# A two-layer hybrid block and a Conformer block: another opening for the first two weight chunks

**Trace summary.** One profiled execution on the slowest core, in us unless ns is written; L12 is line 12 of the kernel. 1 busy time (PEld: TensorE's weight loads), 2 busy tenths in 40 slices (PEclk: granted clock), 3 DMA queues, 4 the chain that ended last, 5 costly groups with the idle time before them and its releaser, 6 DMA issues.

```text
span 2626.0 us, 30302 instructions
## 1 busy us (share of the span) xinstructions
PE 2528.4 (96%) x11686; PEld 1999.7 (76%) x11686; DVE 1060.3 (40%) x1579; ACT 710.4 (27%) x912; POOL 1007.6 (38%) x327
## 2 busy tenths in 40 slices
PE   7998999989999999989999999999999888999998
PEld 5866787668788888658888888888888656888886
DVE  5473724648422315965223111422311466522301
ACT  2333223322222122242222222222122353222221
POOL 3421243213344343124444444444434565444442
PEclk9999999999999999999999999999999889999999
DMA  3321122202222222512222233322224001222222
GB/s 137 112 81 65 63 102 101 72 34 81 96 96 96 79 98 100 143 52 96 96 96 81 99 108 127 130 96 96 79 97 161 33 1 49 97 96 96 81 99 76
DMA packets 42033, 235.83 MB, mean 90 GB/s; under 512 B 5344, under 2 KB 5344, under 8 KB 21472
## 3 DMA queue, kind: packets, MB, share of 16 engines
q1 hardware_dynamic: 41808, 232.60, 25.7%
q10 hardware_dynamic: 144, 2.10, 0.2%
HBM read 222.86 MB, written 6.29 MB: 87 GB/s over the span
## 4 chain that ended last, share of the span: by engine, by line
PE 89%; DVE 6%; issue 3%; ACT 2%; POOL 0%; SPq 0%; DMA 0%; DVEq 0%; ACTq 0%; POOLq 0%
PE ps L1372 27%; PE ps L1374 26%; PE ps L1373 26%; PE ps L1724 2%; PE ps L1646 1%; PE ps L1735 1%; PE ps L1608 1%; PE ps L1579 1%; PE ps L1615 1%; PE ps L1710 1%; PE ps L1558 1%; PE ps L1386 1%; PE ps L1567 1%; DVE small L1089 1%; DVE score L1083 0%
## 5 line engine op out<-in xcount | busy, mean ns | idle before, releaser
L489 POOL TENSOR_TENSOR w_lo<-raw,w_hi 128x2048 fp32r<-128x2048 f32 (+1 forms) x212 | 901.6, 4253 | 1430.5 <-ACT w_hi L598 1430.5
L1372 PE MATMUL ps<-x_hi,w_hi 128*128 128x512 f32 x2048 | 809.3, 395 | 20.6 <-DVE x_lo L875 18.1
L1374 PE MATMUL ps<-x_hi,w_lo 128*128 128x512 f32 x2048 | 800.1, 391 | 0.0
L1373 PE MATMUL ps<-x_lo,w_hi 128*128 128x512 f32 x2048 | 799.4, 390 | 0.0
L598 ACT ACTIVATE w_hi<-raw 128x2048 fp32r<-128x2048 f32 (+1 forms) x220 | 385.3, 1751 | 350.8 <-PE ps L1374 343.4
L1372 PEld LDWEIGHTS ps<-x_hi,w_hi 128*128 128x128 f32 x2048 | 385.8, 188 | 112.3 <-issue 29.3
L1374 PEld LDWEIGHTS ps<-x_hi,w_lo 128*128 128x128 f32 x2048 | 385.8, 188 | 81.5
L1373 PEld LDWEIGHTS ps<-x_lo,w_hi 128*128 128x128 f32 x2048 | 386.3, 189 | 77.4
L985 DVE TENSOR_TENSOR tmp<-ps,rms_b 128x512 f32<-128x512 f32 x88 | 60.9, 692 | 589.2 <-PE ps L1374 578.6
L1372 PE MATMUL ps<-hid_hi,w_hi 128*128 128x512 f32 x704 | 278.1, 395 | 0.0
L1374 PE MATMUL ps<-hid_hi,w_lo 128*128 128x512 f32 x704 | 278.1, 395 | 0.0
(11 more groups left out here) (200 smaller groups left out, 2471.6 us busy)
## 6 DMA issues: line engine op xcount, KB each, us to landing
raw<-in_w_up SPq DMA_DIRECT2D x88, 1024.0 KB, 4.9
raw<-in_w_down SPq DMA_DIRECT2D x64, 704.0 KB, 4.1
raw<-in_w_feat SPq DMA_DIRECT2D x24, 1024.0 KB, 4.9
raw<-in_w_pw SPq DMA_DIRECT2D x12, 1024.0 KB, 5.1
raw<-in_w_tok SPq DMA_DIRECT2D x8, 1024.0 KB, 4.9
raw<-in_w_out SPq DMA_DIRECT2D x8, 1024.0 KB, 4.9
shifted<-conv_in SPq DMA_DIRECT2D x80, 67.5 KB, 2.1
bias<-in_bias_t SPq DMA_DIRECT2D x8, 512.0 KB, 6.0
```

The source lines that it names most:

```text
L489: nc.gpsimd.tensor_tensor(w_lo[:, s, 0:w], raw[:, s, 0:w], w_hi[:, s, 0:w].bitcast(f32), ALU.subtract).then_inc(lo_ready, 1)
L1372: nc.tensor.matmul(out, hi, src_hi, start=start, stop=False, skip_group_check=True)
L1373: nc.tensor.matmul(out, hi, src_lo, start=False, stop=False, skip_group_check=True)
L1374: return nc.tensor.matmul(out, lo, src_hi, start=False, stop=stop, skip_group_check=True)
```

**Old kernel.**

| | before |
|---|---|
| median of 3 runs | 2628.47 us (2627.49 to 2636.64) |
| the profiled execution's own time | 2627.77 us |
| its span in the profile | 2626.0 us |
| PE busy | 2528.4 us (96%) |
| DVE busy | 1060.3 us (40%) |
| POOL busy | 1007.6 us (38%) |
| ACT busy | 710.4 us (27%) |
| chain that ended last | PE 89%, DVE 6%, issue 3%, ACT 2% |

**Task.**

```python
def rms_norm(x, gain=None):
    y = xf * lax.rsqrt(jnp.mean(xf * xf, axis=-1, keepdims=True) + EPS)
    ...
def hybrid_layer(x, norm_gain, w_in, w_out, rel_bias, cos, sin):
    hn = rms_norm(x, norm_gain)
    proj = hn @ w_in.astype(hn.dtype)          # 1024 -> 4096
    aq, ak, av, ag, rq, rk, rv, rg = jnp.split(proj, cuts, axis=-1)
    ...
def reference(...):
    x = first_block(x, positions, norm_gain, w_in, w_out, rel_bias, final_gain)
    return second_block(x, ...)
```

**Change tried.** The first chunk is loaded in two halves with semaphores of their own, the x tiles two by two, the gains of the first norm ahead and the other vectors behind. ScalarE rounds x (with the gain as its scale) as well as the first two chunks, and squares x afterwards. VectorE makes the low parts of x and of the first two chunks, and adds the squares after them. GpSimd begins with the third chunk, once the squares are summed; ScalarE rounds that chunk ahead of the norm's root. TensorE first multiplies constants 16 times, takes the first chunk's products in another order, and makes the norm's sums and rows inside the second chunk.

```diff
--- before.py
+++ after.py
@@ -109,6 +109,8 @@
         return self.fori.__exit__(*error)
 
 
+WARM_PRODUCTS = 16
+HEAD_ORDER = [(0, 0), (1, 0), (0, 1), (1, 1)] + [(k, t) for k in range(2, KD) for t in range(2)]
 ATT_UNITS = ATT_PAIRS * ST
 RET_PRODUCTS = 8 * 2 * KD
 LEAD, SHARE = 4, 7
@@ -266,7 +268,12 @@
     lo_ready = semaphore("lo_ready")
     chunk_done = semaphore("chunk_done")
     banks_free = [semaphore("banks_free0"), semaphore("banks_free1")]
-    x_loaded = [semaphore("x_loaded0"), semaphore("x_loaded1")]
+    x_loaded = [semaphore(f"x_loaded{i}") for i in range(KD // 2)]
+    gains_loaded = semaphore("gains_loaded")
+    head_loaded = semaphore("head_loaded")
+    head_rounded = semaphore("head_rounded")
+    head_low = semaphore("head_low")
+    x_rounded = semaphore("x_rounded")
     vecs_loaded = semaphore("vecs_loaded")
     pos_loaded = semaphore("pos_loaded")
     bias_loaded = [semaphore("bias_loaded0"), semaphore("bias_loaded1")]
@@ -397,12 +404,19 @@
                 for i in range(start, pairs):
                     pair(i)
 
-        sp.dma_start(vecs[:, :], vecs_d).then_inc(vecs_loaded, 16)
-        sp.dma_start(raw[:, 0, :], w_feat[0, 0, :, :]).then_inc(raw_full[0], 16)
-        for half in range(2):
-            for k in range(KD // 2 * half, KD // 2 * (half + 1)):
-                sp.dma_start(x[:, k, :], x_t[k, :, :]).then_inc(x_loaded[half], 16)
+        def load_x(i):
+            for k in range(2 * i, 2 * i + 2):
+                sp.dma_start(x[:, k, :], x_t[k, :, :]).then_inc(x_loaded[i], 16)
+
+        sp.dma_start(vecs[:, 0:KD], vecs_d[:, 0:KD]).then_inc(gains_loaded, 16)
+        sp.dma_start(raw[:, 0, 0:CHUNK // 2], w_feat[0, 0, :, 0:CHUNK // 2]).then_inc(head_loaded, 16)
+        load_x(0)
+        sp.dma_start(raw[:, 0, CHUNK // 2:CHUNK], w_feat[0, 0, :, CHUNK // 2:CHUNK]).then_inc(raw_full[0], 16)
+        load_x(1)
         sp.dma_start(raw[:, 1, :], w_feat[0, 1, :, :]).then_inc(raw_full[1], 16)
+        load_x(2)
+        load_x(3)
+        sp.dma_start(vecs[:, KD:N_VECS], vecs_d[:, KD:N_VECS]).then_inc(vecs_loaded, 16)
         def load_bias(l, pair):
             sp.dma_start(bias[:, pair % 2, :, :], bias_d[l, 2 * pair:2 * pair + 2].rearrange("h p n -> p h n"))\
                 .then_inc(bias_loaded[pair % 2], 16)
@@ -490,7 +504,11 @@
                                         ALU.subtract).then_inc(lo_ready, 1)
 
         def low_parts(name):
-            if phase_chunks[name] > 2:
+            if name == "att_in0":
+                pool.wait_ge(squares_summed, KD)
+                for i in range(1, phase_chunks[name] // 2):
+                    low_pair(name, i)
+            elif phase_chunks[name] > 2:
                 with pool.Fori(0, phase_chunks[name] // 2) as i:
                     low_pair(name, i)
             else:
@@ -624,7 +642,7 @@
             def pair(i, last=False, first_pair=False):
                 if not (first_pair and second_rounded):
                     high_part(name, i, 1)
-                rounded_ahead = first_pair and name == "up0"
+                rounded_ahead = first_pair and name in ("att_in0", "up0")
                 if rounded_ahead:
                     high_part(name, i + 1, 0)
                 if norm and first_pair:
@@ -699,15 +717,28 @@
                 ins.then_inc(v_ready, 1)
             return finish
 
-        high_part("att_in0", 0, 0)
+        def round_x(j):
+            act.wait_ge(x_loaded[j // 2], 32)
+            nc.scalar.activation(x_hi[:, j, :], x[:, j, :], ACT.Copy, scale=col("norm0", j)).then_inc(x_rounded, 1)
+
+        half = CHUNK // 2
+        act.wait_ge(head_loaded, 16)
+        nc.scalar.activation(w_hi[:, 0, 0:half], raw[:, 0, 0:half], ACT.Copy).then_inc(head_rounded, 1)
+        act.wait_ge(gains_loaded, 16)
+        round_x(0)
+        round_x(1)
+        act.wait_ge(raw_full[0], 16)
+        nc.scalar.activation(w_hi[:, 0, half:CHUNK], raw[:, 0, half:CHUNK], ACT.Copy).then_inc(hi_ready, 1)
+        round_x(2)
+        round_x(3)
+        high_part("att_in0", 0, 1)
+        for j in range(4, KD):
+            round_x(j)
+        for j in range(KD):
+            if j >= 6:
+                act.wait_ge(squares_summed, j - 5)
+            nc.scalar.activation(tmp[:, j % 6, :], x[:, j, :], ACT.Square).then_inc(squares_ready, 1)
         act.wait_ge(vecs_loaded, 16)
-        for j in range(KD):
-            act.wait_ge(x_loaded[j // (KD // 2)], 16 * KD // 2)
-            if j == KD // 2:
-                high_part("att_in0", 0, 1)
-            if j >= 2:
-                act.wait_ge(squares_summed, j - 1)
-            nc.scalar.activation(tmp[:, 4 + j % 2, :], x[:, j, :], ACT.Square).then_inc(squares_ready, 1)
         act.wait_ge(eps_made, 1)
 
         for l in range(DEPTH):
@@ -1026,12 +1057,30 @@
         nc.vector.memset(zeros, 0.0)
         nc.vector.memset(eps_rms, RMS_EPS).then_inc(eps_made, 1)
         dve.wait_ge(eps_made, 1)
+        clear_sum("att_in0")
+
+        def head_low_part(start, end, rounded, made):
+            dve.wait_ge(rounded, 1)
+            nc.vector.tensor_tensor(w_lo[:, 0, start:end], raw[:, 0, start:end], w_hi[:, 0, start:end].bitcast(f32),
+                                    ALU.subtract).then_inc(made, 1)
+
+        head_low_part(0, CHUNK // 2, head_rounded, head_low)
+        for j in range(KD):
+            if j == 2:
+                head_low_part(CHUNK // 2, CHUNK, hi_ready, lo_ready)
+            dve.wait_ge(x_rounded, j + 1)
+            nc.vector.scalar_tensor_tensor(out=x_lo[:, j, :], in0=x[:, j, :], scalar=col("norm0", j),
+                                           in1=x_hi[:, j, :].bitcast(f32), op0=ALU.mult,
+                                           op1=ALU.subtract).then_inc(x_split, 1)
+        dve.wait_ge(hi_ready, 2)
+        nc.vector.tensor_tensor(w_lo[:, 1, :], raw[:, 1, :], w_hi[:, 1, :].bitcast(f32), ALU.subtract)\
+            .then_inc(lo_ready, 1)
+        for j in range(KD):
+            dve.wait_ge(squares_ready, j + 1)
+            dve.wait_ge(squares_summed, j)
+            nc.vector.scalar_tensor_tensor(out=sq_sum[:, :], in0=sq_sum[:, :], scalar=1.0, in1=tmp[:, j % 6, :],
+                                           op0=ALU.mult, op1=ALU.add).then_inc(squares_summed, 1)
         dve.wait_ge(vecs_loaded, 16)
-        clear_sum("att_in0")
-        for j in range(KD):
-            dve.wait_ge(x_loaded[j // (KD // 2)], 16 * KD // 2)
-            split(j, "norm0", x_split)
-            add_squares("att_in0", j, 4 + j % 2)
 
         for l in range(DEPTH):
             name = f"att_in{l}"
@@ -1412,6 +1461,20 @@
                 if k in between:
                     between[k]()
 
+        def head_tiles():
+
+            for n, (k, t) in enumerate(HEAD_ORDER):
+                if (k, t) == (0, 0):
+                    pe.wait_ge(head_low, 1)
+                if (k, t) == (0, 1):
+                    pe.wait_ge(lo_ready, 1)
+                if t == 0:
+                    pe.wait_ge(x_split, k + 1)
+                at = (KD * t + k) * P
+                ins = product(ps[:, t, :], w_hi[:, 0, at:at + P], w_lo[:, 0, at:at + P], x_hi[:, k, :],
+                              x_lo[:, k, :], k == 0, k == KD - 1)
+            ins.then_inc(chunk_done, 1)
+
         def layer(name, norm=None, split_name=None, after_pair=None):
 
 
@@ -1423,7 +1486,7 @@
 
             fitted = [{}, {}]
             if norm == "att_in0":
-                fitted = [{KD - 1: sums}, {2: rows}]
+                fitted = [{}, {4: sums, 6: rows}]
             elif norm == "up0":
                 fitted = [{3: lambda: norm_sums("final_gain"), 6: lambda: norm_rows("final_gain")},
                           {4: sums, KD - 1: rows}]
@@ -1439,7 +1502,9 @@
                         pe.wait_ge(banks_free[s], uses[name] + i)
                     if first_pair and updated is not None:
                         pe.wait_ge(x_updated, updated + KD - (1 - s) * (2 if two_a_chunk else 1))
-                    if first_pair and s == 0 and split_name:
+                    if first_pair and s == 0 and name == "att_in0":
+                        head_tiles()
+                    elif first_pair and s == 0 and split_name:
                         two_tiles(name, i, s, x_split, KD * split_no[split_name], fitted[0])
                     elif first_pair and s:
                         two_tiles(name, i, s, between=fitted[1])
@@ -1509,6 +1574,8 @@
                 tiles(i)
 
         pe.wait_ge(consts_made, 2)
+        for _ in range(WARM_PRODUCTS):
+            nc.tensor.matmul(ps[:, 7, 0:P], ones[:, :], ident[:, :], start=True, stop=True)
         for l in range(DEPTH):
             layer(f"att_in{l}", f"att_in{l}", f"att_in{l}")
             pe.wait_ge(rms_ready, sum_no[f"att_in{l}"] + 1)
```

**Forecast.** TensorE, busy for 96% of the span, was taken to bound the kernel. The opening's terms put the third chunk's start near 35.4 us, 11.5 us earlier, giving 2617.0 us, 8 times in 10 between 2613.5 and 2621.0.

**Outcome.** New time over old: 0.996, so close to no change.

| | before | after |
|---|---|---|
| median of 13 runs | 2633.97 us (2627.05 to 2636.98) | 2623.45 us (2614.57 to 2626.09) |
| the profiled execution's own time | 2627.77 us | 2623.45 us |
| its span | 2626.0 us | 2621.7 us |
| PE busy | 2528.4 us (96%) | 2538.0 us (97%) |
| DVE, POOL, ACT busy | 1060.3, 1007.6, 710.4 us | 1049.5, 1001.5, 714.9 us |

The ratio after to before is 0.996, with a 95% interval of 0.9948 to 0.9973: about 10.5 us less. The median before is now 5.5 us higher than the one of three runs ahead of the prediction. The runs of each kernel lie in two groups some 7 us apart (before: 6 of 13 up to 2628.6 us and 7 from 2633.97 us; after: 5 up to 2618.26 us and 8 from 2622.43 us), and the two profiled executions stand in different groups; group against group the change gives 10.7 us (2628.16 to 2617.44, medians) and 11.4 us (2635.47 to 2624.07).

What follows compares the result with a forecast made beforehand.

Steps and rivals of the forecast that it cites:

- GpSimd's subtraction, which held VectorE's first rounding: Opening, before: GpSimd's 4.50 us part made VectorE's rounding take 3.96 us, so the first product waited until 14.9 us.
- a second such hold: Opening, before: VectorE held again beside GpSimd, leaving TensorE idle for 3.2 us around 23 us.
- the landing of the first half chunk: Opening loads: counted back at 2.8 us a megabyte, the first half of the first weight chunk lands near 5.0 us.
- the split of x tile 4: Opening, VectorE: x tile 4 split near 15.3 us, its 24 remaining products ending near 20.8 us.
- a slow start: First chunk's products on TensorE: they end near 21.8 us rather than 20.8 us if early products run slow.
- Forecast for the third chunk's start: End of the opening on TensorE: third chunk starts near 35.4 us, 11.5 us earlier than before.
- Everything behind that point is products at full rate, so I price its shift: Behind the third chunk's start: all later work moves with that start, 11.5 us earlier, giving 2617.0 us.
- a change within half a per cent: Whole kernel: time within 0.5% of before, chance 0.71, against 0.26 for faster and 0.03 for slower.
- The way to slower: First two chunks: all 96 products at 0.43 us, third chunk near 52 us, time 2633.5 us; slower by over 0.5%: 0.03.

**Why the opening came out as forecast and the time did not.**

**The main cause.** The change starts the third weight chunk at 35.00 us instead of 46.87 us, because no GpSimd subtraction holds VectorE in the opening any more, the first chunk is worked on by halves, TensorE runs at full rate from its first product, and the third chunk is rounded ahead of the norm. What follows is the same work: 11.9 us at that point, 10.5 us by the medians of 13 runs. By the starts of the products, the first one comes 5.7 us earlier (9.18 instead of 14.92 us), a stop of 3.3 us around 23 us is gone, and so are two runs of products 0.43 instead of 0.23 us apart, 4.3 us together. Against that stand three short waits of 0.5, 0.5 and 0.8 us, where the kernel before had one of 0.6 us. That comes to about 12.1 us, within 0.3 us of what was measured.

**What bound the opening: right, and wider than said.** The prediction named GpSimd's subtraction, which held VectorE's first rounding for 3.96 us, and a second such hold. Taking only the second one out of the kernel before, by letting VectorE subtract the second chunk, started the third chunk at 42.25 us, 4.6 us earlier, 0.5 us of it by an earlier arrival of x in that execution. Giving the first low parts back to GpSimd in the kernel after cost 3.7 us, because the operation that now makes x's low part was held as well, 4.59 us for 0.75 us of work. The Trainium skill says in "SBUF — State Buffer", section "SBUF: two separate sides", that VectorE and GpSimd take one pair of ports in turns, for a whole instruction, where VectorE works in a two-port mode or reads two operands of SBUF. The traces agree for all three kinds of operation seen held: 3.96 us for a tensor-scalar that takes 0.48 us free, 5.06 us for a tensor-tensor of 0.68 us, and these 4.59 us.

**The terms: two missed, and they nearly cancelled.** The prediction put the landing of the first half chunk at 5.0 us and the split of x tile 4 (the fifth) at 15.3 us; rounding began at 5.94 us and the split was ready at 15.84 us, because the loads came 0.5 to 0.9 us later than counted back from the kernel before. Against that stood 1 us allowed for a slow start that did not come: behind the products on constants the later ones started 0.23 us apart, at a granted clock of 1.00 (2.4 GHz). With the products on constants left out, twelve products ran 0.43 us apart and the third chunk came 1.4 us later, 0.3 us of it by a later landing of x. That spacing is the one that stands in the kernel before at a granted clock of 0.50 (1.2 GHz, 27.17 to 30.57 us); the clock's row of the first products themselves reads 1.00. The Trainium skill's "TensorE: Matmul & The Clock Gate", Part 1, calls the slow state the default, which activity releases. By the spacing the traces agree: with nothing ahead of it the first product ran slow, with 6.3 us of products on constants and 0.76 us of rest ahead of it at full rate. Forecast for the third chunk's start 35.4 us, measured 35.00 us: the closeness is in part luck.

**Left out: how much the early rounding carries.** Rounding the third chunk ahead of the norm's root was a clause in the sum, without a price. Undone alone, it moved the third chunk to 40.34 us, 5.3 us later, the largest of the parts that were undone. Loading the first chunk in one piece cost 3.7 us: the first product came 2.6 us later and another twelve products were slow, in part made up because the waits for x fell away. These parts overlap and do not add up to 11.9 us.

**The step that failed: "Everything behind that point is products at full rate, so I price its shift", subtracted from 2628.47 us.** The difference was sound, 11.5 us forecast against 10.5 us measured, and a change within half a per cent was the likelier case and came. The time was not: 2623.45 us lies outside 2613.5 to 2621.0. Of the 6.5 us by which it missed 2617.0 us, 5.5 us lie in the base: the three runs before were 2627.49, 2628.47 and 2636.64 us, and their median lay that much under the median of 13, 2633.97 us. The other 1.0 us lies in the difference. The kernel before spreads over 9.9 us in 13 runs, so a range of 7.5 us around one value was narrower than one kernel's own spread. What makes the time vary is seen in the stick-breaking attention, which is not products at full rate. Its first to last score product took from 128.9 to 137.6 us over eight profiles, and the granted clock over that stretch goes with it: 0.85 or 0.86 in the three of 129 us, 0.82 in the two of 135 us, 0.80 in the three of 137 us. The changed kernel itself, executed twice, took 134.8 us for it at 0.82 and 129.1 us at 0.85, with total times of 2623.45 and 2614.70 us. The profile before showed the place: a granted clock of 0.86 over that stretch, where the projections around it stand at 1.00.

**The way to slower** asked for all 96 products of the first two chunks at 0.43 us and 52 us for the third chunk. In the kernel after none of the 96 was slow; only the first behind a wait or behind the norm's small products took 0.30 to 0.35 us to the next. Even without products on constants only twelve were slow.

**Still open:** what decides in an execution how the granted clock runs in the stick-breaking attention. It varied with the kernel unchanged, so the change is not needed for it. Whether a shifted start makes one course likelier is neither shown nor excluded: executions whose first score product started at nearly the same time took nearly the same (2049.2 and 2049.8 us: 134.8 and 134.6; 2052.2 and 2052.6 us: 137.4 and 137.3), but starts at 2056.0 and 2056.6 us gave 137.6 and 128.9 us.

**What to carry to other kernels.**

Before pricing work on VectorE, look for GpSimd operations on SBUF at the same time: here the VectorE operations that lasted as long as the GpSimd one beside them (3.96 us beside 4.50, 5.06 beside 4.80, 4.59 beside 4.60) were being held. Moving the GpSimd work to VectorE can be faster than sharing (2.29 us against 4.57 us for one chunk here, with nothing held). A short wait for a part does not bound what making it earlier is worth once everything in front of it gets faster: TensorE had waited 0.4 us for the third chunk's low part, and rounding that chunk early turned out to carry 5.3 us. Count the part's own chain from the last thing that it needs. And where a stage's granted clock is under 1, take the base of a forecast and its range from many runs, and compare the change itself in the trace at the point where it ends.

**What was not expected of the hardware.**

- A scalar-tensor-tensor of VectorE with two operands in SBUF is held by GpSimd like a tensor-scalar: 4.59 us instead of 0.75 us, against 3.96 us instead of 0.48 us.
- How much products on constants helped hung on the rest behind them: with 0.76 us behind them the next products were 0.23 us apart, with 3.56 us behind them (the first chunk loaded in one piece) twelve were 0.43 us apart; with rests of 2.08 and 1.75 us and three products between them (the first low parts given back to GpSimd) eight were.
- The same 704 products of the stick-breaking attention kept TensorE busy for 122.95 us in one execution of a program and 117.68 us in another, at a granted clock of 0.84 against 0.87.
- At the start of an execution the clock's row need not show the slow rate: it reads 1.00 while products start 0.43 us apart (the kernel before, 14.92 to 20.17 us), where later stretches with that spacing read 0.50 (27.17 to 30.57 us).
